# Sharing the final weighted row sums of a mixture-of-experts layer anew between VectorE, TensorE and GpSimd

**Profiler page.** How to read it: one execution, slowest core, us unless ns; L and a number is a source line. 1 busy time by engine, 2 the same in 40 slices (tenths; PEclk the granted TensorE clock), 3 DMA queues, 4 the chain that set the end, 5 groups by cost and what they waited for, 6 DMA issues and landing times.

```text
span 630.7 us, 9237 instructions
## 1 busy us (share of the span) xinstructions
PE 599.2 (95%) x3575; PEld 412.6 (65%) x3575; DVE 249.2 (40%) x577; ACT 229.2 (36%) x435; POOL 138.8 (22%) x229
## 2 busy tenths in 40 slices
PE   8899999998999997999999999999999999878896
PEld 8788778895666564566788756656656655545554
DVE  3654154323563875378473772111111111101217
ACT  6816424343464454576344632212212212111220
POOL 8100001120133332234310102232232232222110
PEclk9799899999999999899999999999999999989999
DMA  8920000007000064000379498999999999999995
GB/s 250 389 86 1 0 2 0 1 1 274 11 2 0 1 266 141 4 1 1 141 289 409 195 377 349 364 388 398 379 387 393 380 392 393 396 391 400 400 386 213
DMA packets 32364, 139.54 MB, mean 221 GB/s; under 512 B 8624, under 2 KB 10720, under 8 KB 19264
## 3 DMA queue, kind: packets, MB, share of 16 engines
q1 hardware_dynamic: 25440, 124.92, 51.3%
q0 software_dynamic: 6304, 11.93, 5.6%
q10 hardware_dynamic: 576, 2.10, 0.8%
HBM read 130.75 MB, written 16.06 MB: 233 GB/s over the span
## 4 chain that ended last, share of the span: by engine, by line
PE 81%; DVE 10%; issue 3%; DMA 2%; ACT 2%; SPq 0%; DVEq 0%; ACTq 0%
PE ps L2222 18%; PE ps L1873 15%; PE ps L2253 9%; PE ps L2060 6%; PE ps L1949 5%; PE ps L2004 5%; PE ps L2180 5%; PE ps L2049 5%; PE ps L2238 2%; DMA w_in_ffcq<-in_w_in 2%; PE ps L2024 2%; PE ps L1846 1%; PE ps L1809 1%; PE ps L2099 1%; DVE sums_s L1630 1%
## 5 line engine op out<-in xcount | busy, mean ns | idle before, releaser
L2222 PE MATMUL ps<-w,xt 128*64 128x256 f32 x1024 | 118.2, 384 | 12.4 <-issue 12.1
L2222 PEld LDWEIGHTS ps<-w,xt 128*64 128x64 f32 x1024 | 77.9, 138 | 59.5 <-issue 30.1
L1562 DVE TENSOR_TENSOR xt<-ps,g_ffn_c 128x512 f32<-128x512 f32 x32 | 22.0, 691 | 185.9 <-PE ps L2180 185.9
L2253 PE MATMUL ps<-w,hT 128*64 128x512 f32 x256 | 61.8, 604 | 0.0
L1241 ACT ACTIVATE hsb<-ps,row_scale 128x256 f32<-128x256 f32 x32 | 15.2, 475 | 112.6 <-PE ps L2222 112.6
L879 POOL DMA_INDIRECT xg<-h_rows,idx x30 | 28.8, 961 | 108.9 <-PE ps L2180 108.6
L871 POOL DMA_INDIRECT y_rows<-yh,idy x29 | 29.4, 1015 | 64.3 <-ACT yh L1263 64.3
L809 POOL TENSOR_SCALAR_AFFINE_SELECT probT<-probT 128x128 f32<-128x128 f32 (+2 forms) x80 | 23.5, 312 | 90.1 <-ACT probT L1158 89.4
L2060 PE MATMUL ps<-probT,vals 128*128 128x512 f32 (+4 forms) x160 | 42.6, 410 | 0.0
L2049 PE MATMUL ps<-qT,kT 68*128 68x400 f32 (+9 forms) x160 | 42.2, 408 | 0.0
L1640 DVE TENSOR_REDUCE nmax<-ps 128x1 bf16<-128x528 f32 (+1 forms) x64 | 28.0, 500 | 25.2 <-PE ps L2025 25.2
(11 more groups left out here) (340 smaller groups left out, 1001.7 us busy)
## 6 DMA issues: line engine op xcount, KB each, us to landing
w<-in_w SPq DMA_DIRECT2D x96, 1024.0 KB
y_rows<-zeros POOLq DMA_DIRECT2D x1, 4096.0 KB, 12.3
yg<-y_rows SPq DMA_DIRECT2D x4, 1024.0 KB, 11.7
x<-in_x SPq DMA_DIRECT2D x4, 512.0 KB, 5.4
w_in_v<-in_w_in SPq DMA_DIRECT2D x1, 2048.0 KB, 10.4
w_in_k<-in_w_in SPq DMA_DIRECT2D x1, 2048.0 KB, 16.0
w_in_q<-in_w_in SPq DMA_DIRECT2D x1, 2048.0 KB, 20.8
w_oa<-in_w_o SPq DMA_DIRECT2D x1, 2048.0 KB, 10.3
```

The costliest lines, as they stand in the source:

```text
L2222: ins = pe.matmul(ps[j * slots:(j + 1) * slots, 2 + b, 0:F], xt[b][:, k, :], w13[s][:, j, k, :], start=(k == 0), stop=(k == DK - 1))
L2253: ins = pe.matmul(ps[q * slots:(q + 1) * slots, 6 + b, :], hT[b][:, m, :], w2s[s][:, m, q * 512:(q + 1) * 512], start=(m == 0), stop=(m == ...
```

**Timings so far.**

- median of 3 runs: 633.73 us (631.4 to 635.51)
- the profiled execution's own time: 632.39 us
- its span in the trace: 630.7 us
- granted TensorE clock, mean: 0.982
- busy share: PE / DVE / ACT / POOL: 95% / 40% / 36% / 22%
- HBM traffic over the span: 233 GB/s

**Reference program.**

```python
w_sel = jax.nn.softmax(top_v, axis=-1) * p_sel
e_idx = g_idx[:, None] * EXPERTS_PER_GROUP + top_i
combine = jnp.sum(jax.nn.one_hot(e_idx, N_EXPERTS, dtype=jnp.float32) * w_sel[..., None], axis=1)
y = jnp.zeros_like(u)
for e in range(N_EXPERTS):
    hid = jax.nn.silu(u @ w1[e]) * (u @ w3[e])
    y = y + combine[:, e:e + 1] * (hid @ w2[e])
return h + y.reshape(B, L, D)
```

**Change tried.**

- GpSimd multiplies both loaded rows of tile 1 by their coefficients and adds them to `x` (four operations of 128x1024 in a chain, each waiting for the one before); VectorE waits for them before its `add_kept(1)`.
- VectorE adds row 0 of tile 0 between its second and its third split, and after the third split row 1 of tile 0, row 0 of tile 2 and row 0 of tile 3: four rows, where it was five. The adds to PSUM sums follow in the same order as before.
- TensorE adds two rows with diagonals (tile 2 row 1, tile 3 row 1), where it was three; GpSimd makes two diagonals.
- `first_slots`, a helper far ahead of the end, counts its first operation with the engine's running semaphore and no more with one of its own.

```diff
-BY_PE = [(NT - 2, 1), (NT - 1, 0), (NT - 1, 1)]
+BY_PE = [(NT - 2, 1), (NT - 1, 1)]
...
+            pool.wait_ge(tile_in[1], 32)
+            for k in range(2):
+                pool.tensor_scalar(yg[1][:, k, :], yg[1][:, k, :], coef[:, 1, k:k + 1], None, ALU.mult
+                                   ).then_inc(pool_added, 1)
+                pool.wait_ge(pool_added, 2 * k + 1)
+                pool.tensor_tensor(x[:, 1, :], x[:, 1, :], yg[1][:, k, :], ALU.add).then_inc(pool_added, 1)
+                if k == 0:
+                    pool.wait_ge(pool_added, 2)
...
-            def add_rows(t, parts=2):
+            def add_row(t, k):
                 dve.wait_ge(tile_in[t], 32)
-                for k in range(parts):
-                    step(dve.scalar_tensor_tensor(out=x[:, t, :], in0=yg[t][:, k, :], scalar=coef[:, t, k:k + 1],
-                                                  in1=x[:, t, :], op0=ALU.mult, op1=ALU.add))
+                step(dve.scalar_tensor_tensor(out=x[:, t, :], in0=yg[t][:, k, :], scalar=coef[:, t, k:k + 1],
+                                              in1=x[:, t, :], op0=ALU.mult, op1=ALU.add))
 
             def add_kept(t):
                 dve.wait_ge(combined, t + 1)
+                if t == 1:
+                    dve.wait_ge(pool_added, 4)
                 dve.tensor_tensor(x[:, t, :], x[:, t, :], pair(2 * t, D), ALU.add).then_inc(out_made, 1)
 
             split_rows(1)
+            add_row(0, 0)
             split_rows(2)
-            add_rows(0)
-            add_rows(1)
-            add_rows(2, 1)
+            add_row(0, 1)
+            add_row(2, 0)
+            add_row(3, 0)
             for t in range(NT):
                 add_kept(t)
...
             combine_loaded(0).then_inc(combined, 1)
-            combine_loaded(1)
-            combine_loaded(2).then_inc(combined, 1)
+            combine_loaded(1).then_inc(combined, 1)
```

More of the change, by code:

```diff
@@ L479, in build @@
         diag_made = sem("diag_made")
-        first_part, first_made, first_done, first_copied = (sem("first_part"), sem("first_made"), sem("first_done"),
-                                                            sem("first_copied"))
+        pool_added = sem("pool_added")
+        first_made, first_done, first_copied = sem("first_made"), sem("first_done"), sem("first_copied")
         out_made, out_stored = sem("out_made"), sem("out_stored")
@@ L594, in unit_emptied, with first_slots @@
                 eng.wait_ge(unit_freed, sum(not of_act(u) for u in units[:n + 1]))
-        def first_slots(eng, p):
+        def first_slots(eng, step, p):
             i = TILE_ORDER[p]
@@ L601, in first_slots @@
                 eng.wait_ge(first_made, p)
[L602 to L606, removed]
+            step(eng.tensor_tensor(first_both[:, :, :].rearrange("p c (e s) -> p c e s", e=2),
+                                   slot_hot[:, i, :, :].rearrange("p c (e s) -> p c e s", e=2),
+                                   ehots[:, i, :, 0:2].unsqueeze(3).to_broadcast([P, 2, 2, slots]), ALU.mult))
             eng.tensor_tensor(first_hot[:, i, :], first_both[:, 0, :], first_both[:, 1, :], ALU.add
@@ L858, in _ @@
             for p in range(LAST):
-                first_slots(pool, p)
+                first_slots(pool, step, p)
             pool.wait_ge(idx_made, 1)
@@ L1694, in _ @@
             positions(LAST)
-            first_slots(dve, LAST)
+            first_slots(dve, step, LAST)
             dve.wait_ge(first_done, 2)
@@ L2312, in combine_loaded @@
                     ins = pe.matmul(ps[:, 2 * t + q, :], coef_diag[n][:, :], yg[t][:, k, q * 512:(q + 1) * 512],
-                                    start=False, stop=(n != 1))
+                                    start=False, stop=True)
                 return ins
```

**Effect.** New time over old: 1.0072, so slower.

The changed kernel takes 638.39 us (median of 20 runs, 635.51 to 640.58) against 633.81 us before (20 runs): ratio 1.0072, 95% interval 1.0058 to 1.0086, so 4.6 us or 0.72% slower, which is within the 1% to which the prediction gave 0.91. The profiled execution took 640.58 us, with a span of 638.9 us.

What follows compares the result with a forecast made beforehand. The prediction took GpSimd's operations as the new limit: done at 624.4 to 627.3 us, then three sums (3.5 us) and the store (3.6), 0.8 to 3.7 us longer, 2.3 likeliest. It predicted 636.0 us, range 632.8 to 639.5.

Steps and rivals of the forecast that it cites:

- The main cause: In the tail, VectorE's second sum could start at 623.3 us but waits for GpSimd, done at 624.4 to 627.3.
- the loss that the prediction worked out: At the kernel's end, the span becomes 0.8 to 3.7 us longer, 2.3 likeliest, ending at 631.5 to 634.4 us.
- GpSimd's chain: In the tail, two multiplications (1.5 to 2.9 us each) and two additions (2.6 each) on GpSimd take 8.2 to 11 us.
- The early first sum: In the tail, VectorE's first sum starts at about 622.1 us, hardly 0.4 us before 622.49, behind tile 3's add.
- The early add: One VectorE add moved ahead of the third split delays that split by about 0.3 us, which TensorE does not feel.
- The way to a gain: In the tail, GpSimd multiplies at a cast's rate and ends by 623.3 us, giving 633.3 us; no separate chance given.

**Why the prediction was right in its range and low in its size.**

Times "behind ScalarE's last copy" are counted from the start of that copy (`y_hi` of the last expert), which lies at 614.50 us in the trace before and at 618.26 us in the one after.

**The main cause, as forecast.** The kernel became slower because a chain of four dependent GpSimd operations on tile 1 takes 12.2 us from the tile's landing, and VectorE's second sum, with two more and the last store behind it, waits 3.98 us for it. With GpSimd's part taken out and tile 1 back on VectorE the kernel took 635.14 us (ratio 1.0011, interval 0.9978 to 1.0044) where the changed kernel took 638.39 (1.0072); with only one row of tile 1 added by GpSimd, and the other left out of the output, the wait was gone and the ratio 1.0021 (0.9983 to 1.0059). The prediction named this wait, and the measured time lies in its range of 632.8 to 639.5 us, 2.4 us above its point of 636.0: it forecast a loss of 2.3 us and 4.6 were measured. That the range holds it is in part luck: the loss that the prediction worked out went up to 3.7 us, and only the width added beyond that covers 4.6.

**The term that was too small: GpSimd's chain.** The prediction had 8.2 to 11 us for it, scaled up from an addition of 512 columns (1.45 us) and a multiplication of 128 columns (0.62 us). Measured were 12.2 us, above its upper bound. Two things were in the gap. First, the multiplication by a per-partition coefficient was at the upper end of its estimate: 2.85 us for 128x1024 undisturbed (forecast 1.5 to 2.9), more than the addition's 2.34 (forecast 2.6). Alone, the chain takes 10.7 us: that was measured in a kernel that leaves out VectorE's three late adds and is otherwise the changed one; it took 636.78 us. Second, the prediction priced each engine by itself. Beside VectorE's adds one addition took 3.04 us and one multiplication 3.69, together 1.5 us more. The 1.5 us of contention and the 1.1 us by which 10.7 exceeds the middle of the forecast (9.6) are 2.6 us, about the 2.3 us by which the forecast loss fell short.

The trace before already held such a collision, inside the very row that the forecast of the addition was scaled from. Its 1.45 us are the mean of six: five took 1.26 to 1.30 us and one 2.35, and that one began 0.08 us behind a VectorE instruction with two inputs in SBUF (the on-chip memory). The VectorE instruction that began during it took 1.79 us, where others of its line took 0.68:

```profile
315.03 1.28 DVE L1457 SCALAR_TENSOR_TENSOR wo_lo<-w_ob,g_mix_c,wo_hi 128x1024 fp32r<-128x1024 f32 x1
315.11 2.35 POOL L828 TENSOR_TENSOR sq_sum<-sq_sum,sq_one 128x512 f32<-128x512 f32 x1 [0.18 <-POOL sq_one L826]
...
316.22 1.79 DVE L1462 TENSOR_TENSOR mix_lo<-mixT,mix_hi 128x512 fp32r<-128x512 f32 x1
```

**The early first sum did not come.** The prediction let VectorE begin its sums 0.4 us earlier than before, at 622.1 us of the trace before; measured from ScalarE's last copy they began 0.64 us later (8.63 against 7.99 us). The limit was named rightly: the add for tile 3 is ahead of all sums and waited 1.17 us for that tile. What was missed is that this add then took 2.12 us instead of 1.28, since it ran into GpSimd's addition (with GpSimd's part taken out, every such add took 1.28 to 1.29); without these 0.84 us the first sum would have begun 0.2 us earlier than before. In the changed kernel this lies under the wait for GpSimd; it shows as the remaining 0.6 us where GpSimd adds only one row.

**What cost nothing, as forecast.** The early add between the second and the third split held the third back by 0.3 us, which TensorE didn't feel: its matmuls for the kept experts' rows ended 5.6 us behind ScalarE's last copy before and after. TensorE ended its diagonals at 627.5 us, 9.3 us behind ScalarE's last copy and not 11.0 as before (625.5 - 614.5), and nothing waited for it in either case. The part ahead of the last expert was unaffected as far as can be told: the tail is 4.4 us longer and the whole kernel 3.7 to 5.5, and with everything of the change kept but GpSimd's chain the tail was 16.45 us against 16.2 before.

**The way to a gain, and why it failed.** The other side of the forecast asked for a multiplication as fast as a cast and a chain that ends by 623.3 us of the trace before, 8.8 us behind ScalarE's last copy. It ended 13.7 us behind it (631.99 - 618.26).

**Where the two engines met.** The trace shows who held up whom. GpSimd's first addition began 0.83 us before one of VectorE's adds ended and took 0.70 us more than undisturbed; its second multiplication began 0.98 us before the end of another and took 0.84 us more; and that add of VectorE's had begun 1.04 us before GpSimd's addition ended and took 0.84 us more than its 1.28. VectorE's sum with one operand in PSUM took 1.22 us beside the multiplication, the same as alone. The Trainium skill, page "SBUF — State Buffer", says in section "Who interferes with whom" that a VectorE instruction with two SBUF inputs contends with a GpSimd instruction that reads SBUF and that one SBUF input does not, outside VectorE's two-port modes; in section "SBUF: two separate sides" it says that the one that starts first keeps the port for its whole instruction and the other blocks. These four rows agree with it, with 0.70, 0.84 and 0.84 us lost where 0.83, 0.98 and 1.04 us were left of the other's instruction. One row doesn't agree with a block for the whole instruction: the VectorE add that began 0.11 us behind a GpSimd multiplication (619.91 against 619.80) took 2.09 us and ended at 622.00, 0.65 us before the multiplication did. It was held for about 0.8 us, not for 2.85; the runs don't show why.

**What to carry to other kernels.**

A weighted row sum that VectorE does here in one fused instruction of 1.28 us is two dependent ones of 2.85 and 2.34 us on GpSimd; handing over two such sums takes 2.6 us from VectorE and puts 10.7 us, 12.2 under contention, into a chain of its own. That does not delay the reader only where that much time lies between the landing of the data and its first reader. Here there were 8.3 us (landing at 1.5 us behind ScalarE's last copy, second sum due at 9.8 us), enough for one row (6.0 us) and not for two. Price both engines together, too: each time VectorE's adds and GpSimd's operations met in this tail, the later starter took 0.7 to 0.85 us longer. And look at the spread inside a group of rows before scaling from its mean.

**What was unexpected of the hardware.**

- GpSimd's multiplication of 128x1024 by a per-partition value (2.85 us) is slower than its addition of two full tiles (2.34 us), though it reads one tile and not two; its casts of 97x1024 took 1.04 to 1.10 us in the kernel before.
- Each collision of the two engines in the tail costs the later starter 0.7 to 0.85 us, on both sides: in the changed kernel VectorE's four adds took 1.27, 2.09, 1.28 and 2.12 us, and with one row by GpSimd the two long ones were again 2.07 and 2.12. The collision at 315 us of the kernel before cost 1.1 us on each side.
- One kernel's executions vary by more than this change: the kernel before took 630.85 to 639.56 us on one chip, with a span of 629.1 us at a mean granted clock of 0.988 and 637.4 us at 0.967. The place of the last expert in a single trace (614.5 to 621.9 us in six traces) is therefore no evidence, while the tail behind it repeated to a few hundredths: GpSimd's chain took 12.19 us in both traces in which it ran whole beside VectorE's adds.
